# Attention stage: order of the next unit's first map of scores and the hyena's way back on TensorE

### What does this kernel compute?

```python
def _diff_scores(q, k, v, lam):
    s = jnp.einsum('bqhmd,bkhmd->bhmqk', q, k).astype(F32) * DIFF_SCALE   # m: two maps of scores
    p = jax.nn.softmax(s, axis=-1)
    attn = p[:, :, 0] - lam * p[:, :, 1]
    return jnp.einsum('bhqk,bkhe->bqhe', attn.astype(v.dtype), v)
...
def _fft_long_conv(u, kf, bias):
    L = u.shape[1]
    uf = jnp.fft.rfft(u.astype(F32), n=2 * L, axis=1)
    y = jnp.fft.irfft(uf * kf, n=2 * L, axis=1)[:, :L]
    return (y + bias.astype(F32) * u.astype(F32)).astype(u.dtype)
```

### What was edited?

The first map of a unit is split in two calls. Its first two pieces (for a context query its only piece) are formed at the end of the iteration before, behind the values and the rows to turn, and ahead of the way back. The piece in the shared bank is formed at the head of its own iteration, behind the way back, and now ahead of the first transposes. The waits go with the pieces: the first two wait for the exponential of the first map of the unit before, the last for that of its second map. The second map still uses `scores(i, 1)`.

```diff
--- before.py
+++ after.py
@@ -1494,6 +1494,24 @@
                         mm = pe.matmul(out, q_s[:, s, m, q * P:(q + 1) * P], k_lo[:, s, m, c:c + w], start=False, stop=True)
                     mm.then_inc(scored, 1)
 
+                def first_map(n, last):
+
+                    h, q = units[n]
+                    s = h % 2
+                    if not last:
+                        if q == tiles[0]:
+                            pe.wait_ge(score_in[s][0], 96 * (h // 2 + 1))
+                        if n:
+                            pe.wait_ge(exped, 2 * (n - 1) + 1)
+                    elif q >= CT and n:
+                        pe.wait_ge(exped, 2 * n)
+                    pieces = [(0, CTX)] if q < CT else [(0, BANK), (BANK, BANK), (2 * BANK, CTX)]
+                    for c, w in pieces[2:] if last else pieces[:2]:
+                        pe.matmul(pS[:, c:c + w], q_s[:, s, 0, q * P:(q + 1) * P], k_hi[:, s, 0, c:c + w], start=True, stop=False)
+                        mm = pe.matmul(pS[:, c:c + w], q_s[:, s, 0, q * P:(q + 1) * P], k_lo[:, s, 0, c:c + w], start=False, stop=True)
+                    if last == (q >= CT):
+                        mm.then_inc(scored, 1)
+
                 def turn(n, b, with_out):
                     h, q = units[n]
                     if b == 0:
@@ -1569,10 +1587,12 @@
                 for i in range(NI):
                     n = step_of(i)
                     turning = batches[i - 2] if 2 <= i < NU + 2 else 0
+                    if i == 0:
+                        first_map(0, False)
+                    if i < NU:
+                        first_map(i, True)
                     if turning > 1:
                         turn(i - 2, 0, False)
-                    if i < NU:
-                        scores(i, 0)
                     if n is not None:
                         forward(n)
                     if turning > 2:
@@ -1592,6 +1612,8 @@
                         if i >= 4:
                             pe.wait_ge(gated, i - 3)
                         turn_rows(r)
+                    if i + 1 < NU:
+                        first_map(i + 1, False)
                     if n is not None:
                         backward(n)
```

### What did one profiled run look like?

How to read it: one execution, slowest core, us unless ns; L and a number is a source line. 1 busy time by engine, 2 the same in 40 slices (tenths; PEclk the granted TensorE clock), 3 DMA queues, 4 the chain that set the end, 5 groups by cost and what they waited for, 6 DMA issues and landing times. The chain is left out here.

```text
span 3831.9 us, 48072 instructions
## 1 busy us (share of the span) xinstructions
PE 3361.1 (88%) x18212; PEld 2741.9 (72%) x18212; DVE 2396.0 (63%) x3945; ACT 1088.3 (28%) x1981; POOL 1086.1 (28%) x774
## 2 busy tenths in 40 slices
PE   6999999999968885886997888999999588858698
PEld 2787888888758784654783676888888488845477
DVE  4134566765459996886564334556875489958665
ACT  2112222212245554332210211222211355522321
POOL 4233334333202322212222423433443022232021
PEclk9999999999979998998998999999999799989899
DMA  5354223223173222334426155323332633133441
GB/s 202 73 159 149 81 93 94 90 91 91 55 211 100 75 72 92 116 108 155 132 77 225 53 122 170 97 73 104 95 95 74 202 91 94 44 114 107 130 150 65
DMA packets 414874, 423.30 MB, mean 110 GB/s; under 512 B 57025, under 2 KB 351425, under 8 KB 413491
## 3 DMA queue, kind: packets, MB, share of 16 engines
q1 hardware_dynamic: 368660, 315.22, 28.4%
q10 hardware_dynamic: 45984, 105.01, 7.8%
HBM read 287.76 MB, written 124.01 MB: 107 GB/s over the span
## 5 line engine op out<-in xcount | busy, mean ns | idle before, releaser
L763 PE MATMUL l_p_acc<-l_u_hi,l_w_hi 128*128 128x512 f32 (+1 forms) x2208 | 605.9, 376 | 27.6 <-ACT l_p_stg L827 11.7
L763 PE MATMUL l_p_acc<-l_u_hi,l_w_lo 128*128 128x512 f32 (+1 forms) x2208 | 588.4, 368 | 0.0
L763 PE MATMUL l_p_acc<-l_u_lo,l_w_hi 128*128 128x512 f32 (+1 forms) x2208 | 586.7, 367 | 0.0
L676 POOL TENSOR_TENSOR l_w_hi<-l_wt,l_p_zero 128x1024 fp32r<-128x1024 f32 x100 | 199.2, 1992 | 918.1 <-PE l_p_acc L763 762.3
L763 PEld LDWEIGHTS l_p_acc<-l_u_hi,l_w_hi 128*128 128x128 f32 x2208 | 384.0, 189 | 103.6 <-issue 28.0
L763 PEld LDWEIGHTS l_p_acc<-l_u_lo,l_w_hi 128*128 128x128 f32 x2208 | 381.2, 189 | 71.7
L763 PEld LDWEIGHTS l_p_acc<-l_u_hi,l_w_lo 128*128 128x128 f32 x2208 | 381.2, 189 | 71.6
L1493 PE MATMUL l_at_pS<-l_at_k_hi,l_at_q 128*128 128x512 f32 (+1 forms) x400 | 166.5, 416 | 125.2 <-ACT l_at_prob L1609 68.7
L678 POOL TENSOR_TENSOR l_w_lo<-l_wt,l_w_hi 128x1024 fp32r<-128x1024 f32 x100 | 268.4, 2684 | 7.8
L1727 DVE TENSOR_REDUCE l_at_nmax<-l_at_pS 128x1 f32<-128x1280 f32 (+1 forms) x144 | 197.2, 1370 | 116.2 <-PE l_at_pS L1494 114.3
L920 DVE TENSOR_TENSOR l_p_R<-l_p_sw,l_p_rs 128x512 f32<-128x512 f32 x72 | 49.6, 689 | 285.3 <-PE l_p_sw L742 285.3
(11 more groups left out here) (350 smaller groups left out, 7260.6 us busy)
## 6 DMA issues: line engine op xcount, KB each, us to landing
l_wt<-w_in SPq DMA_DIRECT2D x104, 512.0 KB, 3.9
l_n_wa<-w_ada SPq DMA_DIRECT2D x10, 2048.0 KB, 16.5
kf_d<-l_p_R SPq DMA_DIRECT2D x72, 256.0 KB, 4.5
xbc_d<-l_p_fin ACTq DMA_DIRECT2D x28, 640.0 KB, 3.0
l_at_K<-kf_d SPq DMA_DIRECT2D x64, 256.0 KB, 3.0
qk_d<-l_p_late ACTq DMA_DIRECT2D x12, 1280.0 KB, 4.6
l_o_rows<-w_out SPq DMA_DIRECT2D x24, 512.0 KB, 4.3
l_oT<-o_d SPq DMA_DIRECT2D x10, 1024.0 KB, 6.9
```

The costliest lines, as they stand in the source:

```text
L676: pool.tensor_tensor(w_hi[m % 2][:], wt[:, m % 2], zero[:].unsqueeze(2).to_broadcast([P, KD, P]), ALU.add).then_inc(w_rounded, 1)
L763: mm = pe.matmul(acc[:, a:a + w], (w_hi, w_lo)[wp][m % 2][:, k], (u_hi, u_lo)[up][:, k, t0 + c:t0 + c + w], start=(k == n == 0), stop=(k = ...
```

### What were the times without the change?

| | before |
|---|---|
| median of 3 runs | 3830.08 us |
| profiled execution, its own time | 3833.66 us |
| span in the trace | 3831.9 us |
| granted TensorE clock, mean | 0.953 |
| TensorE busy | 3361.1 us (88%) |
| VectorE busy | 2396.0 us (63%) |
| ScalarE busy | 1088.3 us (28%) |
| first map and second map, k_hi matmuls (L1493) | 400, 166.5 us |
| the same, k_lo matmuls (L1494) | 400, 144.6 us |

### What happened to the run time?

Run time stayed within half a per cent, up by 0.25%.

The changed kernel takes 3841.11 us (median of 20 runs, 3831.08 to 3851.69) against 3829.48 us (20 runs, 3819.55 to 3843.22). The ratio is 1.0025, with a 95% interval of 1.0015 to 1.0035: slower by about 9.6 us (0.0025 of 3829.48), between 5.7 and 13.4 us; the medians lie 11.6 us apart.

The account below looks back on a forecast made before the run. The prediction took a loop through TensorE and ScalarE to bound the kernel where the change acts. 14 us of waits less 5 us from VectorE's earlier start gave 9 us more, 3839 us; it predicted 3838 us, range 3827 to 3851.

Parts of the forecast that it names:

- The loop: Stretch of latent units: TensorE's whole work plus one ScalarE round trip sets each 10.67 us unit; the change removes none.
- The wait: Next transform, behind the way back: 0.79 us slack after ScalarE's copy turns into a wait of 0.2 to 0.3 us.
- The count: Latent units of both layers: some 55 pay 0.25 us each, 14 us together.
- What comes back: VectorE starts earlier, first map complete about 0.4 us sooner; helps only where VectorE holds TensorE up: 5 us, both layers.
- The sum: Whole kernel: 14 us of cost against 5 us returned, 9 us more, 3839 us.
- The other side: Copy's wait costs 0.35 us in all 60 or so units, nothing comes back: 3851 us; chance of slower 0.38.

### Why was the prediction right?

The forecast was a kernel slower by some 9 us, just inside the 0.3% that it took as no change (3838 us, range 3827 to 3851, no change the likeliest at 0.50); 3841.11 us came, 9.6 us or 0.25% more by the ratio.

**The main cause.** The two score pieces, four matmuls of a unit's first map, had covered ScalarE's copy out of the PSUM bank that the hyena's way back and its next transform share. Moved ahead of the way back, they no longer do: TensorE's load of weights waits 0.25 us for the copy's end in each steady unit, and the unit grows from 10.67 to 10.95 us. Over both layers these waits of weight loads grew from 3.4 to 15.4 us. That the copy is the cause was shown by shortening it alone, from 0.60 to 0.28 us (a quarter of its columns), in the changed kernel: the unit fell back to 10.67 us and the whole to 0.999 of before (0.9974 to 1.0006). The same short copy in the kernel before left its unit at 10.67 us. (Both leave out three quarters of the way back's result; they measure time only.)

**The loop: right.** The forecast said that a unit is TensorE's whole work plus one round trip to ScalarE, so that moving matmuls within it takes nothing out. TensorE's wait for the exponential is 1.07 us in both kernels.

**The wait: right, its size in part by luck.** It was worked out as about 1.0 us of moved matmuls less the 0.79 us between the copy's end and the next transform: 0.2 to 0.3 us. The unit grew by 0.28. But the way back came only 0.92 us later, which leaves 0.13; another 0.05 us pass from the copy's end to the load of weights, and about 0.10 are lost as the first weights are no longer loaded under the matmul ahead of them. The forecast named neither of these two. That the cost is what exceeds the slack, and not what is moved, was shown with only one of the two pieces ahead: 0.33 us of slack remained and the unit stayed at 10.67 us.

**The count: too high.** 55 latent units at 0.25 us were to cost 14 us. In the two traces 42 latent units that another latent unit follows grew by 0.18 to 0.36 us, together 12.3 us. The units in which VectorE holds TensorE up did not grow (in layer 1 two units of 12.04 and 12.05 us before have 12.05 and 12.04 after), and those around context queries follow another course.

**What comes back: too high, and partly from elsewhere.** 5 us were to come back by VectorE's earlier start. From the first exponential to the last, the two layers are 3.45 and 7.16 us longer, together 10.6 us, so only 1.7 of the 12.3 us come back, on balance of four things. VectorE's wait of 1.03 us ahead of the maximum did vanish in a steady unit, and shortened nothing. The first three units of both layers are 1.7 us shorter in sum, and the units not named here, most of them around context queries, about 0.9; that VectorE's earlier start did this is not shown. Two larger swings in layer 0, one unit longer by 1.74 us and one shorter by 2.57, go with TensorE's granted clock, which the forecast had not considered.

The fourth the forecast had wrong by leaving it out: two units at the end of layer 0, where the hyena's steps are over and no transform follows, grew by 0.86 and 0.85 us. There the pieces had covered another copy, the one that empties the bank of turned probabilities between the first and the second transposes. In the first of the two the second transposes started without a wait before; after, they wait 0.69 us for this copy:

```profile
1438.62 0.60 PE L1509 MATMUL l_at_pT<-ident,l_at_mix 128*128 128x128 f32 x4
...
1447.31 0.66 PE L1527 MATMUL l_at_pT<-ident,l_at_mix 128*128 128x128 f32 x4 [0.69 <-ACT l_at_mixT L1638]
```

With the short copy of the way back, both units kept this wait of 0.69 us and their length (10.32 and 10.18 us, against 9.47 and 9.33 before), so it is a cost of its own.

**The sum: close, in part by luck.** The cost was put 1.7 us too high and what comes back 3.3 us too high, and the two errors offset each other in part; the two swings of the clock, unforeseen, offset each other to 0.8 us.

**The other side.** The forecast's way to 3851 us was the wait in every unit with nothing given back. The wait came, but with 0.28 us and in fewer units.

**What was not tried.** A copy in two halves, so that the next transform could start on the emptied half of the bank, might take the wait away without leaving work out; no run tried it. The Trainium skill, page "PSUM — Partial Sum Buffer", section "PSUM bank collisions raise a hardware error", says that two engines may not access one bank on the same partitions at once, whatever the columns; no run here shows that. A second bank was not free (the stage's tiles take all eight: five for scores, three of one each).

### What carries over to other kernels?

Before work is moved out of a gap between two users of one buffer, ask what it hides there: matmuls that look as if they could stand anywhere may be covering another engine's copy. Measure the slack at the place from which the work goes (end of the copy to start of the next writer), and compare it with what is moved: here 0.46 us fitted into 0.79, 0.92 did not. Do so for every buffer that the moved work stood between: here a second one, the bank of turned probabilities, cost 0.85 us in each of two units. An engine's wait that disappears (VectorE's 1.03 us) is worth nothing while another loop sets the period.

### What was not expected of the hardware?

Of the places inside this stage where TensorE's granted clock fell to its lower level, the change took one away and made another; ahead of both TensorE had stood idle for 0.56 to 2.59 us at a time. The view of stretches (us; busy us and instructions by engine; PEclk is the granted clock as a share of full speed) shows, for the kernel before, a stretch with few matmuls, in which TensorE waited 2.59 us for VectorE, the way back and the first map behind it, and a stretch after:

```profile
1296.00:1299.90 3.90, 0.75 (x5) 0.52 (x4) 3.87 (x6) 0.38 (x1) 3.90 (x7) 0.87 0.33 134
1299.90:1305.60 5.70, 5.69 (x23) 5.43 (x24) 4.58 (x10) 3.01 (x8) 0.26 (x1) 0.50 0.20 58
1305.90:1309.00 3.10, 3.10 (x26) 3.00 (x25) 2.51 (x4) 1.07 (x3) 0.00 (x0) 1.00 0.03 5
```

At 0.50, which is 1.2 of 2.4 GHz, the 16 matmuls of the way back took 3.78 us; in the changed kernel, at 1.00, the same ones took 2.05:

```profile
1299.91 3.78 PE L1566 MATMUL l_at_pH<-l_at_R,l_at_inv 128*128 128x128 f32 x16 [2.59 <-DVE l_at_R L1770]
...
1308.83 2.05 PE L1584 MATMUL l_at_pH<-l_at_R,l_at_inv 128*128 128x128 f32 x16 [1.69 <-DVE l_at_R L1792]
```

In the changed kernel the four matmuls of the two pieces stand in that gap, TensorE's wait is 1.69 us, and the clock stays at 1.00; that unit is 2.57 us shorter. At another unit the opposite happened: behind a few matmuls the clock fell in the changed kernel, where it had stayed at 1.00 before, and the unit is 1.74 us longer. By an estimate from the rows, 4.60 us at 0.63 instead of 1.00 cost 1.7 us, and 5.70 us at 0.50 cost 2.85, near the two differences. The changed kernel, first the unit that kept its clock, then the one that lost it, and last the place of the latter in the kernel before:

```profile
1304.00:1308.80 4.80, 2.45 (x14) 1.72 (x13) 4.77 (x6) 0.45 (x2) 4.80 (x7) 1.00 0.27 109
1308.80:1311.00 2.20, 2.05 (x16) 1.86 (x16) 2.20 (x4) 0.80 (x1) 0.28 (x1) 1.00 0.45 134
...
1199.00:1201.50 2.50, 0.79 (x6) 0.52 (x4) 2.50 (x6) 0.58 (x2) 1.40 (x2) 1.00 0.00 0
1201.60:1206.20 4.60, 4.60 (x23) 4.21 (x24) 4.25 (x12) 1.61 (x3) 0.00 (x0) 0.63 0.23 61
...
1193.20:1195.30 2.10, 0.70 (x5) 0.54 (x5) 2.10 (x4) 0.28 (x1) 1.40 (x2) 1.00 0.00 0
1195.30:1199.90 4.60, 4.60 (x37) 4.42 (x38) 4.53 (x13) 3.69 (x11) 0.00 (x0) 1.00 0.22 61
```

In the unit that lost it TensorE had been idle for 0.56 and 1.21 us, and before the change for 0.56 and 1.40 us at the same place without losing its clock. Both outcomes came again with the first transposes put back ahead of the last piece (13.46 and 12.54 us for the two units, against 13.46 and 12.73 after and 11.72 and 15.30 before). With the short copy in the changed kernel only the gain came (11.72 and 12.72), and with only one of the two pieces moved neither (11.72 and 14.85). Each is one trace, and why the clock falls at the one place and not at the other was not settled.
